# The last MLP chunk reordered: second products of the first three tiles ahead of the third group's first products

### Which function is being tuned?

```python
h = _rmsnorm(x, p["norm_mlp"]) * (1 + sc2) + sh2
f = jnp.square(jax.nn.relu(jnp.dot(h, p["w_mlp1"])))      # 1024 -> 4096
x = x + g2 * jnp.dot(f, p["w_mlp2"]).astype(x.dtype)      # 4096 -> 1024
...
y = _rmsnorm(x, norm_out)                                 # both token streams
```

### What does the change do?

In the last chunk alone, the TensorE makes four first products, then the second products of tiles 0 to 2, then the two first products of the third token group, then the other second products. All second products of this chunk use banks 4 to 7, the first products keep banks 0 to 3. VectorE's order follows: four squares, both low halves, six gates, two squares, the final scaling of tiles 0 and 1, then the other gates. The TensorE's last chunk moves out of its loop.

```diff
@@ -1219,24 +1219,38 @@
             dve.wait_ge(s.sqr, ch * 12 + (2 * i + 2))
             tt(FL[:, m, cols], FT[i % 2][:], FH[:, m, cols].bitcast(F32), ALU.subtract).then_inc(s.f_ready, 1)
 
-        def gate(ch, i):
+        def gate(ch, i, last):
             cond = 0 if i // 2 < L else 1
             dve.wait_ge(s.mm_dve, ch * 18 + (B_STRAIGHT + i + 1))
             dve.wait_ge(s.acc, ch * 18 + (ADDED + max(i - 3, 0)))
-            tt(BT[i % 4][:], BANK[(6 + i) % 4][:], GBT[:, cond, (i % 2) * 512:(i % 2) * 512 + 512], ALU.mult).then_inc(s.ev_dve, 1)
+            tt(BT[i % 4][:], BANK[4 + i % 4 if last else (6 + i) % 4][:], GBT[:, cond, (i % 2) * 512:(i % 2) * 512 + 512], ALU.mult).then_inc(s.ev_dve, 1)
 
         dve.wait_ge(s.gb_in, 32)
 
-        def chunk(ch, last=False):
+        def chunk(ch):
             for i in range(6):
                 square(ch, i)
                 if i in (3, 4):
                     lo_loop(ch, i - 1, 0)
             for i in range(18):
-                gate(ch, i)
-                if not last and i in (2, 6):
+                gate(ch, i, False)
+                if i in (2, 6):
                     lo_loop(ch, 0 if i == 2 else 1, 1)
-                if last and i >= 5 and i % 2 == 1:
+
+        def last_chunk(ch):
+            for i in range(4):
+                square(ch, i)
+            for i in (2, 3):
+                lo_loop(ch, i, 0)
+            for i in range(6):
+                gate(ch, i, True)
+            for i in (4, 5):
+                square(ch, i)
+            for t in range(2):
+                final(t)
+            for i in range(6, 18):
+                gate(ch, i, True)
+                if i >= 9 and i % 2 == 1:
                     final(i // 2 - 2)
 
         def final(t):
@@ -1247,7 +1261,7 @@
         with dve.Fori(0, NFC - 1) as ch:
             chunk(ch)
         dve.wait_ge(s.no_in, 16)
-        chunk(NFC - 1, last=True)
+        last_chunk(NFC - 1)
         final(TT - 2)
         final(TT - 1)
 
@@ -1536,20 +1550,20 @@
                                  k == 0, k == KB - 1)
                 last.then_inc(s.mm_act, 1)
 
-        def back(ch):
+        def back(ch, outs, last):
             pe.wait_ge(s.w_split, ch * 4 + (W1 + 4))
-            for i in range(18):
+            for i in outs:
                 t, n = i // 2, i % 2
                 pe.wait_ge(s.f_ready, ch * 6 + 2 * (t // 3 + 1))
-                if i < 4:
+                if i < 4 and not last:
                     pe.wait_ge(s.ev_act, ch * 6 + (A_STRAIGHT + 3 + i))
-                else:
+                elif i >= 4:
                     pe.wait_ge(s.ev_dve, ch * 18 + (ADDED + i - 3))
                 for r in range(2):
                     w = w_slot(W1 + 2 + r)
-                    last = three(BANK[(6 + i) % 4][:], (FH[:, r, t * P:(t + 1) * P], FL[:, r, t * P:(t + 1) * P]),
+                    ins = three(BANK[4 + i % 4 if last else (6 + i) % 4][:], (FH[:, r, t * P:(t + 1) * P], FL[:, r, t * P:(t + 1) * P]),
                                  (WH[w][:, n * 512:n * 512 + 512], WL[w][:, n * 512:n * 512 + 512]), r == 0, r == 1)
-                last.then_inc(s.mm_dve, 1)
+                ins.then_inc(s.mm_dve, 1)
 
 
         pe.wait_ge(s.w_split, W_OUT2 + N_HALF)
@@ -1567,11 +1581,17 @@
             hidden(0, [t - (TT - LAG + 1)])
             turn_tile(t, XN[t % 2], TT)
         hidden(0, range(LAG - 1, 6))
-        back(0)
-        with pe.Fori(1, NFC) as ch:
+        back(0, range(18), False)
+        with pe.Fori(1, NFC - 1) as ch:
             pe.wait_ge(s.w_split, ch * 4 + (W1 + 2))
             hidden(ch, range(6))
-            back(ch)
+            back(ch, range(18), False)
+        end = NFC - 1
+        pe.wait_ge(s.w_split, end * 4 + (W1 + 2))
+        hidden(end, range(4))
+        back(end, range(6), True)
+        hidden(end, range(4, 6))
+        back(end, range(6, 18), True)
 
     block.__exit__(None, None, None)
 
```

### What did one profiled run look like?

One profiled execution on the slowest core, in us unless ns is written; L12 is line 12 of the kernel. 1 busy time (PEld: TensorE's weight loads), 2 busy tenths in 40 slices (PEclk: granted clock), 3 DMA queues, 4 the chain that ended last, 5 costly groups with the idle time before them and its releaser, 6 DMA issues.

```text
span 1353.5 us, 18586 instructions
## 1 busy us (share of the span) xinstructions
PE 1227.0 (91%) x6479; PEld 1060.9 (78%) x6479; DVE 859.0 (63%) x1353; ACT 327.8 (24%) x594; POOL 456.8 (34%) x367
## 2 busy tenths in 40 slices
PE   3869898677995797999999999999999999999994
PEld 0169896454764786998998998998998898899893
DVE  1679799877991748646546546645645645655648
ACT  2372324314221447400110110110110110110013
POOL 1100001100100043165356347347337437536536
PEclk9969899788998899999999999999999999999998
DMA  8814143643454351212101102101101101101003
GB/s 197 287 32 94 61 82 114 226 68 103 84 156 121 76 170 55 71 32 62 39 23 62 46 16 62 53 25 46 62 21 41 62 31 31 62 31 31 31 0 139
DMA packets 82633, 101.63 MB, mean 75 GB/s; under 512 B 28322, under 2 KB 65350, under 8 KB 82340
## 3 DMA queue, kind: packets, MB, share of 16 engines
q1 hardware_dynamic: 60864, 81.38, 20.5%
q0 software_dynamic: 4448, 16.29, 4.3%
q10 hardware_dynamic: 17284, 3.47, 1.3%
HBM read 89.53 MB, written 9.49 MB: 73 GB/s over the span
## 4 chain that ended last, share of the span: by engine, by line
PE 76%; DVE 11%; issue 3%; ACT 3%; DMA 3%; POOL 2%; ACTq 1%; POOLq 0%; DVEq 0%
PE bank L1262 22%; PE bank L1263 22%; PE bank L1264 22%; POOL acc L477 2%; DMA raw<-in_w_ada 2%; PE bank L1275 1%; PE bank L1440 1%; PE bank L1439 1%; DVE x_lo L888 1%; DVE w_lo L892 1%; ACTq L491 1%; PE bank L1391 1%; ACT x_hi L520 1%; DVE fold_p L991 1%; PE bank L1454 1%
## 5 line engine op out<-in xcount | busy, mean ns | idle before, releaser
L477 POOL TENSOR_TENSOR acc<-acc,gated 128x512 f32<-128x512 f32 x288 | 401.3, 1393 | 391.1 <-DVE gated L1226 352.1
L1262 PE MATMUL bank<-x_hi,w_hi 128*128 128x384 f32 x992 | 334.9, 338 | 26.3 <-issue 18.3
L1263 PE MATMUL bank<-x_lo,w_hi 128*128 128x384 f32 x992 | 333.4, 336 | 0.0
L1264 PE MATMUL bank<-x_hi,w_lo 128*128 128x384 f32 x992 | 333.2, 336 | 0.0
L1226 DVE TENSOR_TENSOR gated<-bank,gate_b 128x512 f32<-128x512 f32 x288 | 193.9, 687 | 116.6 <-PE bank L1264 100.5
L1262 PE MATMUL bank<-w_hi,f_hi 128*128 128x512 f32 x576 | 224.3, 389 | 0.6 <-DVE gated L1226 0.6
L1264 PE MATMUL bank<-w_hi,f_lo 128*128 128x512 f32 x576 | 224.4, 390 | 0.0
L1263 PE MATMUL bank<-w_lo,f_hi 128*128 128x512 f32 x576 | 224.4, 390 | 0.0
L1262 PEld LDWEIGHTS bank<-x_hi,w_hi 128*128 128x128 f32 x992 | 187.8, 189 | 27.5 <-issue 18.7
L775 ACT ACTIVATE relu<-bank 128x384 f32<-128x384 f32 x96 | 47.2, 493 | 650.5 <-PE bank L1264 648.9
L1216 DVE TENSOR_TENSOR f_tmp<-relu 128x384 f32<-128x384 f32 x96 | 65.7, 685 | 213.8 <-ACT relu L775 213.5
(11 more groups left out here) (283 smaller groups left out, 1246.8 us busy)
## 6 DMA issues: line engine op xcount, KB each, us to landing
raw<-in_w_mlp SPq DMA_DIRECT2D x64, 512.0 KB
raw<-in_w_ada SPq DMA_DIRECT2D x48, 512.0 KB
x_tile<-in_x_sample POOLq DMA_DIRECT2D x8, 512.0 KB, 8.5
raw<-in_w_in SPq DMA_DIRECT2D x8, 512.0 KB
raw<-in_w_out SPq DMA_DIRECT2D x8, 512.0 KB
x_again<-in_x_sample POOLq DMA_DIRECT2D x8, 512.0 KB, 4.5
out<-acc SPq DMA_DIRECT2D x8, 512.0 KB, 2.6
u_rows<-proj ACTq DMA_DIRECT2D x4, 576.0 KB, 2.8
```

The source lines that it names most:

```text
L477: GP.tensor_tensor(a, a, BT[i % 4][:], ALU.add).then_inc(s.acc, 1)
L1262: mm(out, sh_, mh, start=first, stop=False)
L1263: mm(out, sh_, ml, start=False, stop=False)
L1264: return mm(out, sl, mh, start=False, stop=last)
```

### How fast was the old version?

| | |
|---|---|
| median of 3 runs | 1355.71 us (1355.52 to 1356.09) |
| profiled execution | 1355.27 us, span 1353.5 us |
| TensorE matmul busy | 1227.0 us (91%) |
| VectorE busy | 859.0 us (63%) |
| GpSimd busy | 456.8 us (34%) |
| mean granted TensorE clock | 0.954 |

### Did it help?

The edit cost 0.56% of the run time.

The median went from 1355.70 us (six runs, 1355.33 to 1356.84) to 1363.37 us (six runs, 1361.12 to 1366.69): a ratio of 1.0056, 95% interval 1.0044 to 1.0069. The change makes the kernel slower by 7.7 us. The profiled execution took 1362.70 us with a span of 1360.8 us.

A forecast was written before the change was run, and what follows sets the result against it. In the last chunk TensorE's first products, then GpSimd's eighteen adds, set the pace; the seventh add 6.4 us late, less 0.8 for one scaling, ends GpSimd 5.6 later: 1361.3 with the tail unchanged. Predicted 1361.8 us, 1359.8 to 1366.5.

The forecast's parts named there:

- That the TensorE would wait for the low halves: Last chunk, before the first second product: TensorE idles from 1302.5 to 1307.0 us until VectorE has made both low halves.
- Six second products at 1.36 us each: TensorE, last chunk: the sooner second products follow each other every 1.36 us, and the six end at 1315.1 us.
- a lower clock: TensorE after its idle time, on the path: a possible slowdown allowed for only by the range's upper end, 1366.5 us.
- That the sooner adds win nothing: GpSimd, last chunk: first add 4.5 us sooner, dry near 1317.9 us, seventh add 6.4 us late at 1329.5.
- The two scalings ahead of the seventh gate: VectorE, last chunk: two final scalings, about 1.6 us each with reciprocals and statistics (estimated), come before the seventh gate.
- That one scaling fewer beside the last twelve adds saves 0.8 us: GpSimd, from the seventh add: one of six final scalings beside the adds is gone, taking 0.8 us off 21.7.
- two adds of the kernel before: GpSimd's adds: one takes 1.30 us alone and 2.10 us beside VectorE's final scaling.

### Why was the prediction right, and where its terms were off?

The prediction said 5.6 us slower by its sum and named 1361.8 us, in a range from 1359.8 to 1366.5; measured were 1363.37 us, 7.7 slower than 1355.70.

**The main cause.** The last chunk's second products for the first three tiles were put ahead of two first products, but they need the low halves of the second weights, and VectorE makes those only behind the fourth square. The TensorE stood still for 4.43 us, then ran part of its second products at a lower granted clock, which cost about 1.7 us more, and everything behind it came later: the last two first products, their squares, the seventh gate, and with it GpSimd's last twelve adds, behind which only the last tile's norm and store are left. With the low halves made behind the second and the third square and nothing else different, the kernel took 1356.98 us, 1.0005 times the kernel before (0.9996 to 1.0014) where the change took 1.0056 times. Counted from the last chunk's first relu, the kernel before ended 7.81 us sooner than the changed one in the traces; the early low halves gave back 6.31 of them.

**That the TensorE would wait for the low halves: right.** Foretold were 4.5 us, read off the fourth relu, the square and two splits of 1.22 us each.

**Six second products at 1.36 us each: the term that was too small.** The prediction had the TensorE go through the first three tiles' second products at the pace of before, 8.16 us. They took 9.91, since the granted clock was 0.52 in 1307.2 to 1310.6 us and the matmuls there started 0.43 us apart instead of 0.23. The prediction had left a lower clock to the upper end of its range. Keeping the TensorE at work in the wait, on a product that nobody used, held the clock at 1.00 and gave back 1.7 us in the trace. The Trainium skill, page "TensorE: Matmul & The Clock Gate", section "Part 1: The HAM clock gate", says that a clock gate sets the array's clock by how busy it has lately been, 1.2 GHz when idle and 2.4 when busy. The two traces agree: 0.52 behind the wait of 4.43 us, 1.00 where the wait was 0.27 us.

**That the sooner adds win nothing: right.** GpSimd made its first add 3.6 us earlier, counted from the chunk's first relu, and ran dry for 11.5 us behind the sixth, since the seventh gate stands behind the third group's squares. The head start was spent in idle time; what stays of it is only that six adds were done when the seventh could start.

**The two scalings ahead of the seventh gate: nearly right.** Estimated at 1.6 us each, they took 2.79 us together, with no add beside them. Moved behind the gates they let the seventh add start 2.78 us sooner, but the profile shows only 1.9 of it at the end, because four scalings instead of three then stand behind VectorE's last gate; in the times (1.0053, 1.0039 to 1.0067) the gain is not shown.

**That one scaling fewer beside the last twelve adds saves 0.8 us: wrong.** Six of the twelve adds took 2.06 to 2.10 us, before and after, and the twelve 21.7 us in all. In the kernel before the scaling of tile 7 began only in the last add's second half (1343.84 against 1342.80); now it began ahead of the last add (1349.47 against 1350.09), and that add was slow, as the last one before had been beside the scaling of tile 6. The rows, VectorE's timeline and the chain that ended last, first before, then after:

```profile
1323.12 2.38 DVE L1245 SCALAR_TENSOR_TENSOR acc<-acc,stat,norm_out_b 128x1024 f32<-128x1024 f32 x1
...
1342.80 2.06 POOL acc L477
...
1343.84 2.09 DVE L1245 SCALAR_TENSOR_TENSOR acc<-acc,stat,norm_out_b 128x1024 f32<-128x1024 f32 x1
...
1349.47 1.54 DVE L1259 SCALAR_TENSOR_TENSOR acc<-acc,stat,norm_out_b 128x1024 f32<-128x1024 f32 x1
...
1350.09 2.06 POOL acc L477
```

The prediction also read two adds of the kernel before, 1.30 us from 1323.13 and 2.10 us from 1324.56, as one alone and one beside a scaling. In the records the scaling from 1323.12 to 1325.50 lies beside both: the first add kept its 1.30 us while the scaling took 2.38 us instead of 1.28, and the second took 2.10. The 0.8 us per scaling is there all the same, on the second add.

Together: 5.6 + 1.8 for the clock, + 0.8 for the adds, - 0.4 for the scalings (3.2 less 2.79) are 7.8 us; the traces show 7.81.

**What is left without the idle time.** With the low halves early, 1.50 us of loss remain in the trace, while the times (0.9996 to 1.0014) don't tell it from nothing. Six second products ahead of the last relu put it 8.22 us later (29.02 instead of 20.80 us behind the first). From it to the seventh add it is 5.54 us instead of 12.26, as six adds are done, but the two scalings now stand in that stretch. 8.22 less 6.72 is 1.50. That the remainder comes from this order is arithmetic on two traces; no run took it apart, and none had early low halves and later scalings together.

**What made no difference.** With the old order of products, the chunk written out behind the loop and banks 4 to 7 kept, the kernel took 1355.26 us, a ratio of 1.000 (0.999 to 1.001).

### What carries over to other kernels?

When work is moved ahead, move all that it waits for: look up in the trace when each operand is ready, on the engine that makes it, and not only when the moved work's own inputs are. A wait that is new on the TensorE can be priced beyond its own length, since the products behind it may run at the lower clock, as here, where 4.43 us of waiting cost about 1.7 us more. And an engine that starts sooner gains nothing if the next piece of its work still comes behind the same operation as before: follow its last piece, not its first.

### What did the hardware show that was not expected?

The clock did not fall while the TensorE waited. The granted clock of the changed kernel, stretch by stretch (it is the third number from the end): two stretches of the wait, the first matmuls behind it, and a stretch soon after.

```profile
core 0: us, PE busy (x) PEld busy (x) DVE busy (x) ACT busy (x) POOL busy (x), PEclk, DMA share, GB/s
1302.02:1304.00 1.98, 0.00 (x0) 0.00 (x0) 1.37 (x3) 0.49 (x1) 0.00 (x0) 1.00 0.00 0
1304.00:1306.40 2.40, 0.00 (x0) 0.00 (x0) 2.38 (x3) 0.00 (x0) 0.00 (x0) 1.00 0.00 0
1306.44:1307.20 0.76, 0.76 (x3) 0.67 (x4) 0.00 (x0) 0.00 (x0) 0.00 (x0) 1.00 0.00 0
...
1308.20:1309.20 1.00, 1.00 (x4) 0.81 (x3) 0.50 (x1) 0.00 (x0) 0.00 (x0) 0.50 0.00 0
```

It stood at 1.00 through the wait and for the first 0.76 us of work, and only then fell; the slow matmuls start from 1307.24 to 1310.59 us. The kernel that differs from the changed one only in that the final scalings of tiles 0 and 1 stand behind later gates showed the same wait of 4.43 us, and slow matmuls from 1311.06 us, 0.8 us after work had begun again. Where the wait was 0.27 us (filled with a repeated product), or none (low halves made early), the six products kept a granted clock of 1.00.
